# A hybrid decoder layer on one core: its prologue by column halves of two modulation chunks

## The chip, the core and the metric

The kernel runs on one core of a Trainium2 chip. Five engines work side by side, each through its own list of instructions in order, and meet only at semaphores: TensorE (PE in the rows; PEld is its weight load), VectorE (DVE), ScalarE (ACT), GpSimd (POOL) and SyncE (SP), which here issues the DMAs. The metric is the device time of one execution in microseconds (us), lower is better.

## What is computed

One decoder layer in float32 on 1024 tokens of 1024 channels: a SwiGLU FFN, a token mixer and a second FFN, each behind an RMS norm whose output is scaled and shifted by vectors worked out from a conditioning vector c. The change touches the way into the first FFN:

```
c_act = silu(c)
mod = c_act @ w_ada + b_ada            # 9 chunks of 1024: sh1, sc1, gt1, sh2, ...
u = rmsnorm(h, ffn1_norm) * (1 + sc1) + sh1
h = h + 0.5 * gt1 * swiglu(u, ffn1_w_in, ffn1_w_out)
h = h + gt2 * token_mixer(...)
h = h + 0.5 * gt3 * swiglu(...)
out = rmsnorm(h, final_norm)
```

## The kernel before

The state h lies with channels on partitions: 8 pieces k of 128 channels, each in two token halves hf of 512. A product in float32 is made of three products of rounded operands (function `three`): high weight by high input, high by low, low by high. So each weight and each input is split: ACT copies the high part into a narrower format, and DVE or POOL subtracts to get the low part (`w_lo`, and `b_low`, `t`, `b` for inputs; buffer numbers are left out of names in rows).

**Prologue.** SP issues the loads in order: eight x tiles, the small vectors, then `ada_full`: for each of the two chunks sh1 and sc1 eight row tiles of 128x1024 (512 KB each), and then the first three FFN weight units into `w_raw`. Meanwhile PE turns x into h, ACT takes the sum of squares of each token and from it the root `x_rs`, and POOL multiplies the identity by the roots (`root_diag`). PE multiplies the x tiles by these diagonals, which gives x times its root, turned, in 16 groups that ACT copies to `unf`. DVE adds up `c_act[k]` times row tile k over 8 tiles, for chunk 0 and then chunk 1, 1024 columns wide (`chunk`, L1752 and L1755). PE sums each result over the partitions by products with ones (`column_sums`, L2469), DVE adds the bias (L1776) and makes `scale_c` (L1782).

**First norm.** For the 16 pieces (hf, k), first all k of half 0: DVE (even k, L1837) or ACT (odd k) scales and shifts `unf` in place, ACT copies the high part, DVE (even, L1843) or POOL (odd, L1053) subtracts the low part.

**First two tiles of the FFN** (`classic`, L2420). Tile 0 has units 0 and 1 (gate and up columns), tile 1 units 2 and 3. Each unit has for each half 8 steps (one per k) of `three` on 512 tokens: 64 steps in all, the first of them waiting piece by piece for the norm. There are three weight slots, so unit 3 is loaded into the slot of unit 0 and split after unit 0 has been used.

**All further tiles** (`fast_tile`, L2522) take 7 products on half-size blocks in place of 8. Their inputs are sums and differences of the four blocks of u: the token sums, four subtractions for each of four piece numbers i (`token_sums`; DVE does i = 0 to 2, L1898 to L1903, POOL i = 3, L1099 to L1104). ACT splits the results (L1276), DVE and POOL take the low parts (L1882, L1090). The tile's own seven weight blocks are made and split by POOL, in order (`tile_sums`, `tile_lows`: L1114 to L1133, low parts L1032), and PE waits for each in turn. The second of the seven products is the one with the sum T2.

The second FFN is the same code, but its norm has another form, which the change takes over: the root of 512 tokens stands spread over all partitions in PSUM (`ms_bank`), and one DVE instruction per piece multiplies it by scale and h (`un_of`, L1803); the shift is added by ACT with the high copy and by DVE with the subtraction (`low_of`, L1811).

All order is written out by hand in each engine's list; no planner decides it.

## Time and profile before

| | us |
|---|---|
| time before, median of 3 runs (lowest to highest) | 2187.25 (2186.45 to 2191.62) |
| the profiled execution: its own time | 2190.72 |
| its span from first to last instruction | 2188.9 |
| PE busy | 2145.5 (98%) |
| POOL busy | 1307.0 (60%) |
| DVE busy | 1300.4 (59%) |
| ACT busy | 816.1 (37%) |

Busy time says only that PE works nearly all the time; in the first 45 us it does not. Times in rows are from the span's start. The profiled execution lies 3.5 us above the median, so differences read from its rows are put onto the median.

### The profile page before, as it was taken

What the parts mean: (1) busy time and instruction counts of PE and PEld (TensorE: products, weight loads), DVE (VectorE), ACT (ScalarE), POOL (GpSimd) and SP (SyncE); (2) the same over time, 40 slices, a digit from 0 to 9 for tenths busy, and PEclk for the clock granted to TensorE, in tenths of its full rate; (3) what the DMA queues carried; (4) which work ended last, traced back from release to release, by engine and by line L of the source; (5) the groups of instructions that cost most, each with busy time, mean ns of one, the idle gap of its engine ahead of it and who ended that gap; (6) DMA issues with size and microseconds to landing.
All of it is one profiled execution on the core that took longest, in us unless ns stands there. A gap on an engine that the chain in (4) does not pass through costs nothing.

```text
span 2188.9 us, 28168 instructions
## 1 busy us (share of the span) xinstructions
PE 2145.5 (98%) x10363; PEld 1762.0 (80%) x10363; DVE 1300.4 (59%) x1987; ACT 816.1 (37%) x1521; POOL 1307.0 (60%) x1042
## 2 busy tenths in 40 slices
PE   7999999999999999999999999999999999999998
PEld 6878888877888777778888888888778888888887
DVE  6956676668956327666666111243955444459956
ACT  7422222234445414355555110023533323244444
POOL 6887878778965432322212333336878878769942
PEclk9999999999999999999999999999999999999999
DMA  7155555558333410011111113111153333356333
GB/s 280 55 167 166 176 165 161 174 189 283 92 101 93 144 49 2 1 40 39 30 30 39 39 48 126 50 49 46 40 172 111 116 101 116 101 203 210 97 101 116
DMA packets 224154, 236.28 MB, mean 108 GB/s; under 512 B 9983, under 2 KB 154514, under 8 KB 223762
## 3 DMA queue, kind: packets, MB, share of 16 engines
q1 hardware_dynamic: 223874, 234.23, 33.6%
q8 instruction: 83, 1.36, 0.3%
q14 instruction: 53, 0.43, 0.1%
q10 hardware_dynamic: 144, 0.26, 0.0%
HBM read 185.69 MB, written 48.76 MB: 107 GB/s over the span
## 4 chain that ended last, share of the span: by engine, by line
PE 60%; DVE 12%; POOL 12%; DMA 7%; issue 4%; ACT 3%; SPq 2%; DVEq 0%; ACTq 0%; POOLq 0%
PE ps L2522 15%; PE ps L2420 14%; PE ps L2629 13%; PE ps L2483 12%; POOL w_lo L1032 6%; DMA ada_half<-in_w_ada 3%; DMA w_raw<-in_ffn_w_in 3%; DVE x_op L1958 2%; POOL w_raw L1133 1%; PE ps L2830 1%; SPq L800 1%; POOL w_raw L1115 1%; POOL s_raw L1114 1%; POOL w_raw L1118 1%; PE ps L2717 1%
## 5 line engine op out<-in xcount | busy, mean ns | idle before, releaser
L2522 PE MATMUL ps<-t,w_hi 128*128 128x512 f32 x1280 | 396.9, 391 | 4.5 <-POOL w_lo L1032 3.2
L1032 POOL TENSOR_TENSOR w_lo<-w_raw,w_hi 128x512 fp32r<-128x512 f32 x240 | 349.2, 1466 | 63.1 <-ACT w_hi L1299 62.4
L2629 PE MATMUL ps<-x_op,w_hi 128*128 128x512 f32 x1208 | 373.9, 390 | 3.4 <-DVE x_op L1958 2.8
L999 POOL TENSOR_SCALAR w_hi<-w_raw 128x1024 fp32r<-128x1024 f32 x55 | 59.1, 1075 | 445.2 <-PE ps L2420 270.0
L1299 ACT ACTIVATE w_hi<-w_raw 128x512 fp32r<-128x512 f32 x240 | 142.9, 624 | 398.7 <-POOL w_raw L1118 181.6
L2522 PEld LDWEIGHTS ps<-t,w_hi 128*128 128x128 f32 x1280 | 238.6, 188 | 59.4 <-POOL w_lo L1032 4.2
L2629 PEld LDWEIGHTS ps<-x_op,w_hi 128*128 128x128 f32 x1208 | 225.9, 188 | 54.6 <-issue 4.2
L1032 POOL TENSOR_TENSOR w_lo<-q,w_hi 128x512 fp32r<-128x512 f32 x132 | 199.2, 1518 | 103.0 <-ACT w_hi L1299 103.0
L2522 PE MATMUL ps<-t,w_lo 128*128 128x512 f32 x640 | 249.2, 389 | 0.0
L2629 PE MATMUL ps<-x_op,w_lo 128*128 128x512 f32 x604 | 235.0, 389 | 0.0
L1958 DVE TENSOR_TENSOR x_op<-x_raw,x_op 128x512 fp32r<-128x512 f32 x154 | 184.8, 1214 | 74.5 <-ACT x_op L1309 73.6
L2522 PE MATMUL ps<-b_low,w_hi 128*128 128x512 f32 x640 | 198.0, 391 | 4.1 <-ACT bufs L1383 2.3
L1771 DVE SCALAR_TENSOR_TENSOR ada_acc<-ada_half,c_act,ada_acc 128x512 f32<-128x512 f32 x98 | 116.2, 1197 | 133.9 <-DMA ada_half<-in_w_ada 133.9
L1309 ACT ACTIVATE x_op<-x_raw 128x512 fp32r<-128x512 f32 x154 | 97.3, 632 | 222.0 <-PE ps L2629 200.1
L1005 POOL TENSOR_TENSOR w_lo<-w_raw,w_hi 128x512 fp32r<-128x512 f32 x124 | 169.9, 1392 | 9.3 <-ACT w_hi L1342 4.2
L2420 PE MATMUL ps<-u_hi,w_hi 128*128 128x512 f32 x384 | 156.5, 408 | 2.1 <-ACT far L1509 1.0
L2420 PE MATMUL ps<-u_lo,w_hi 128*128 128x512 f32 x384 | 150.7, 392 | 0.0
L2420 PE MATMUL ps<-u_hi,w_lo 128*128 128x512 f32 x384 | 150.6, 392 | 0.0
L2522 PEld LDWEIGHTS ps<-b_low,w_hi 128*128 128x128 f32 x640 | 119.5, 188 | 31.9 <-ACT bufs L1383 4.4
L2522 PEld LDWEIGHTS ps<-t,w_lo 128*128 128x128 f32 x640 | 120.1, 188 | 25.3
L2629 PEld LDWEIGHTS ps<-x_op,w_lo 128*128 128x128 f32 x604 | 113.4, 188 | 23.5
L2522 PE MATMUL ps<-b_low,w_lo 128*128 128x512 f32 x320 | 124.6, 389 | 0.0
(319 smaller groups left out, 4271.2 us busy)
## 6 DMA issues: line engine op xcount, KB each, us to landing
w_raw<-in_ffn_w_in SPq DMA_DIRECT2D x88, 512.0 KB, 4.1
hid_dram<-hid_raw SPq DMA_DIRECT2D x154, 256.0 KB, 5.2
x_raw<-hid_dram SPq DMA_DIRECT2D x154, 256.0 KB, 2.7
ada_half<-in_w_ada SPq DMA_DIRECT2D x112, 256.0 KB, 2.8
w_raw<-in_w_in SPq DMA_DIRECT2D x41, 512.0 KB, 3.9
q<-in_ffn_w_out SPq DMA_DIRECT2D x6, 1536.0 KB, 9.4
ada_full<-in_w_ada SPq DMA_DIRECT2D x16, 512.0 KB, 13.3
q<-in_ffn_w_out SPq DMA_DIRECT2D x2, 2816.0 KB, 14.6
```

Source lines behind the costliest of these rows:

```text
L800: sp.dma_start(hid_dram[what, t // 2], hid_raw[:, what, :]).then_inc(hid_out, 16)
L999: nc.gpsimd.tensor_scalar(w_hi[:, slot, :], w_raw[:, slot, :], 1.0, 0.0, ALU.mult, ALU.add).then_inc(w_high, 1)
L1005: low_ = nc.gpsimd.tensor_tensor(w_lo[:, slot, half(c)], w_raw[:, slot, half(c)], w_hi[:, slot, half(c)].bitcast(F32), ALU.subtract)
L1032: nc.gpsimd.tensor_tensor(lo, src, hi.bitcast(F32), ALU.subtract).then_inc(hs_ready, 1)
L1299: nc.scalar.activation(hs_place(n)[0], src, ACT.Copy).then_inc(wa_high, 1)
L1309: nc.scalar.activation(x_op[:, n % 3, 0, :], x_raw[:, n % 4, :], ACT.Copy).then_inc(x_high, 1)
L1771: nc.vector.scalar_tensor_tensor(acc, ada_half[:, c, :], c_act[:, k:k + 1], acc, ALU.mult, ALU.add).then_inc(half_used, 1)
L1958: nc.vector.tensor_tensor(x_op[:, n % 3, 1, :], x_raw[:, n % 4, :], x_op[:, n % 3, 0, :].bitcast(F32), ALU.subtract).then_inc(x_ready, 1)
L2420: mm = nc.tensor.matmul(out_, w[i], x[j], start=(start and q == 0), stop=(stop and q == 2))
L2483: mm = nc.tensor.matmul(ps[bank + hf][:], w[:, slot, c], u[:, hf, k, :], start=(k == 0 and u is u_hi and w is w_hi), stop=(k == KT - 1 and ...
L2522: mm = nc.tensor.matmul(ps[bank][:], w[i], x[:, k, :], start=(first and k == 0 and q == 0), stop=(k == 3 and q == 2), skip_group_check=True)
L2629: mm = nc.tensor.matmul(ps[down_bank(p) + m][:], w[:, tile(m)], x_op[:, n % 3, x, :], start=(p in (0, 1, 3) and k == 0 and q == 0), stop=( ...
```

## The change

The row tiles of chunks sh1 and sc1 are loaded, added up and summed in two column halves of 512. The 16 loads of the first half (`ada_early`, 256 KB each, both chunks of a row tile together) come ahead of the first three weight units, the 16 of the second half (`ada_late`) behind them. DVE's order becomes: accumulate half 0 for both chunks, its bias and scale, the norm of k = 0 to 3 in both token halves, accumulate half 1, its bias and scale, the norm of k = 4 to 7. PE does the first four steps of units 0 and 1 (both halves) and of unit 2 (half 0), then the column sums of half 1, then unit 2's four steps of half 1; the rest of `classic` skips what is done.

The roots are spread in the form of the second FFN: ACT (no longer POOL) makes `root_diag`, PE multiplies it by a matrix of ones into PSUM (8 products), and the 16 groups of x times diagonals on PE with ACT's 16 copies to `unf` are gone. All three first weight units are copied by ACT before the norm, and POOL takes unit 2's low part inside the norm instead of behind it. Reloads of slots 0 and 1 wait for the low parts of all three units. Names of semaphores are shared to save some, and counts in later waits rise by constants.

```diff
+            def ada_first(m, k, c):
+                sp.dma_start(ada_part(m, k, c), a["w_ada"][0][k * P:(k + 1) * P, m * D + c * HALF:m * D + (c + 1) * HALF]
+                             ).then_inc(late_in[k // 2] if c else ada_in[k], 16)
...
                 if f == 0:
+                    for k in range(KT):
+                        for m in range(2):
+                            ada_first(m, k, 0)
                     gate_col(f, 0, 0, None)
                     up_col(f, 1, 0, None)
                     gate_col(f, 2, 1, None)
+                    for k in range(KT):
+                        for m in range(2):
+                            ada_first(m, k, 1)
...
                     first_low(0, 0)
                     first_low(1, 0)
+                    lows(n, 0, (1, 3))
+                    lows(n, 1, (1,))
+                    classic_low(0, 2)
+                    lows(n, 1, (3,))
                     first_low(0, 1)
-                    lows(n, 0, (1,))
                     first_low(1, 1)
-                    lows(n, 0, (3, 5, 7))
+                    lows(n, 0, (5, 7))
+                    lows(n, 1, (5, 7))
...
-            pool.wait_ge(lam_s, 2)
-            for t in range(TT):
-                if t % 4 == 0:
-                    pool.wait_ge(rstd_ready, t // 4 + 1)
-                nc.gpsimd.tensor_scalar(root_diag[:, t, :], ident[:], x_rs[:, t:t + 1], None,
-                                        ALU.mult).then_inc(root_ready, 1)
...
+                act.wait_ge(rstd_ready, hf + 1)
+                for t in range(4 * hf, 4 * hf + 4):
+                    nc.scalar.activation(root_diag[:, t, :], ident[:], ACT.Copy,
+                                         scale=x_rs[:, t:t + 1]).then_inc(root_ready, 1)
...
+            for c in range(3):
+                classic_high(0, c)
+            norm(0)
...
+            def first_chunks(c):
                 for k in range(KT):
-                    piece_ = ada_full[:, KT * m + k, :]
-                    dve.wait_ge(ada_in[m * KT // 2 + k // 2], 32)
-                    if k == 0:
-                        nc.vector.tensor_scalar(acc, piece_, c_act[:, 0:1], None, ALU.mult).then_inc(ada_used, 1)
-                    else:
-                        dve.wait_ge(ada_used, KT * m + k)
-                        nc.vector.scalar_tensor_tensor(acc, piece_, c_act[:, k:k + 1], acc,
-                                                       ALU.mult, ALU.add).then_inc(ada_used, 1)
+                    if c == 0:
+                        dve.wait_ge(ada_in[k], 32)
+                    elif k % 2 == 0:
+                        dve.wait_ge(late_in[k // 2], LATE_IN)
+                    for m in range(2):
+                        acc = ada_acc01[m][:, half(c)]
+                        if k == 0:
+                            nc.vector.tensor_scalar(acc, ada_part(m, k, c), c_act[:, 0:1], None, ALU.mult).then_inc(ada_used, 1)
+                        else:
+                            dve.wait_ge(ada_used, 2 * KT * c + 2 * k + m - 1)
+                            nc.vector.scalar_tensor_tensor(acc, ada_part(m, k, c), c_act[:, k:k + 1], acc,
+                                                           ALU.mult, ALU.add).then_inc(ada_used, 1)
+            def first_mods(c):
+                four = slice(4 * c, 4 * c + 4)
+                dve.wait_ge(ada_sum, c + 1)
+                for m in range(2):
+                    nc.vector.tensor_tensor(mod[:, m * KT + 4 * c:m * KT + 4 * c + 4], sum_cols(m, c)[:, four],
+                                            vecT[:, m * KT + 4 * c:m * KT + 4 * c + 4],
+                                            ALU.add).then_inc(mod_ready if c else part_ready, 1)
+                if c:
+                    dve.wait_ge(mod_ready, 2)
+                else:
+                    dve.wait_ge(part_ready, PART_READY + 2)
+                nc.vector.scalar_tensor_tensor(scale_c[:, 0, four], mod[:, KT + 4 * c:KT + 4 * c + 4], 1.0,
+                                               fm("ffn1_norm")[:, four], ALU.add, ALU.mult).then_inc(scale_ready, 1)
+                dve.wait_ge(scale_ready, c + 1)
...
+            def first_norm(c):
+                for i in range(8 * c, 8 * c + 9):
+                    if i < 8 * c + 8:
+                        un_of(0, i)
+                    if i % 2:
+                        low_of(0, i - 1)
...
-            chunk(0)
+            first_chunks(0)
+            first_mods(0)
+            first_norm(0)
+            first_chunks(1)
+            first_mods(1)
+            first_norm(1)
...
-            chunk(1)
-            chunk_out(0)
-            chunk_out(1)
-            scale(0, "ffn1_norm")
-            first_norm()
...
+            def first_sums(c):
+                pe.wait_ge(ada_used, 2 * KT * (c + 1))
+                for m in range(2):
+                    for j in range(4 * c, 4 * c + 4):
+                        mm = nc.tensor.matmul(sum_cols(m, c)[:, j:j + 1], ada_acc01[m][:, tile(j)], ones[:, 0:1],
+                                              start=True, stop=True)
+                mm.then_inc(ada_sum, 1)
...
+            def first_quarters():
+                pe.wait_ge(hs_ready, 2)
+                for hf in range(2):
+                    for k in range(4):
+                        for i in range(2):
+                            classic_step(0, 0, hf, i, k)
+                pe.wait_ge(hs_ready, 4)
+                for hf in range(2):
+                    if hf == 1:
+                        first_sums(1)
+                        pe.wait_ge(mod_ready, 2)
+                    for k in range(4):
+                        classic_step(0, 1, hf, 0, k)
...
+                        if f == 0 and k < 4 and (t, i) != (1, 1):
+                            continue
...
+            for hf in range(2):
+                pe.wait_ge(root_ready, 4 * hf + 4)
+                for t in range(4 * hf, 4 * hf + 4):
+                    mm = nc.tensor.matmul(ps[2 + hf][:, tile(t % 4)], ones[:], root_diag[:, t, :], start=True, stop=True)
+                mm.then_inc(x_t, 1)
+            pe.wait_ge(vecT_ready, 1)
+            pe.wait_ge(lam_e, 1)
+            first_sums(0)
+            pe.wait_ge(h_act, H_ACT)
+            pe.wait_ge(h_dve, H_DVE)
```

On DVE, the prologue from the first accumulation to the second norm piece stood so before (`ada_full` are the loaded row tiles, `ada_acc` the two accumulators):

```order
L1752 TENSOR_SCALAR ada_acc<-ada_full,c_act 128x1024
L1755 SCALAR_TENSOR_TENSOR ada_acc<-ada_full,c_act,ada_acc 128x1024 x7
L2390 TENSOR_TENSOR lams<-lams 128x1
L2392 TENSOR_SCALAR lams<-lams 128x1
L1752 TENSOR_SCALAR ada_acc<-ada_full,c_act 128x1024
L1755 SCALAR_TENSOR_TENSOR ada_acc<-ada_full,c_act,ada_acc 128x1024 x7
L1776 TENSOR_TENSOR mod<-ps,vecT 128x8 x2
L1782 SCALAR_TENSOR_TENSOR scale_c<-mod,vecT 128x8
L1837 TENSOR_SCALAR unf<-unf,scale_c,mod 128x512 x2
L1843 TENSOR_TENSOR b_low<-unf,b_low 128x512
```

The same place on DVE now, up to the scale of the second half:

```order
L1741 TENSOR_SCALAR ada_acc<-ada_early,c_act 128x512 x2
L1744 SCALAR_TENSOR_TENSOR ada_acc<-ada_early,c_act,ada_acc 128x512 x14
L1752 TENSOR_TENSOR mod<-ps,vecT 128x4 x2
L1759 SCALAR_TENSOR_TENSOR scale_c<-mod,vecT 128x4
L1812 SCALAR_TENSOR_TENSOR unf<-ps,scale_c,h 128x512 x2
L1820 SCALAR_TENSOR_TENSOR b_low<-unf,mod,b_low 128x512
...
L1741 TENSOR_SCALAR ada_acc<-ada_late,c_act 128x512 x2
L1744 SCALAR_TENSOR_TENSOR ada_acc<-ada_late,c_act,ada_acc 128x512 x14
L1752 TENSOR_TENSOR mod<-ps,vecT 128x4 x2
L1759 SCALAR_TENSOR_TENSOR scale_c<-mod,vecT 128x4
```

The second 16 accumulations moved behind eight norm pieces (of which two lines stand here), and the sums, bias and scale come twice.

On POOL, the work from the end of the masks to the token sums stood so before (the first line is the roots' diagonals, `w_lo` low parts of weight units by halves, `b_low`, `t` and `b` low parts of the norm):

```order
L1160 TENSOR_SCALAR root_diag<-ident,x_rs 128x128 x8
L1020 TENSOR_TENSOR w_lo<-w_raw,w_hi 128x512 x3
L1053 TENSOR_TENSOR b_low<-unf,b_low 128x512
L1020 TENSOR_TENSOR w_lo<-w_raw,w_hi 128x512
L1053 TENSOR_TENSOR b_low<-unf,b_low 128x512 x3
L1053 TENSOR_TENSOR t<-unf,t 128x512 x2
L1053 TENSOR_TENSOR b<-unf,b 128x512 x2
L1005 TENSOR_TENSOR w_lo<-w_raw,w_hi 128x512 x2
L1099 TENSOR_TENSOR unf<-unf 128x512
```

and stands so now:

```order
L1029 TENSOR_TENSOR w_lo<-w_raw,w_hi 128x512 x2
L1060 TENSOR_TENSOR b_low<-unf,b_low 128x512 x2
L1060 TENSOR_TENSOR t<-unf,t 128x512
L1014 TENSOR_TENSOR w_lo<-w_raw,w_hi 128x512 x2
L1060 TENSOR_TENSOR t<-unf,t 128x512
L1029 TENSOR_TENSOR w_lo<-w_raw,w_hi 128x512 x2
L1060 TENSOR_TENSOR b_low<-unf,b_low 128x512 x2
L1060 TENSOR_TENSOR b<-unf,b 128x512 x2
L1109 TENSOR_TENSOR unf<-unf 128x512
```

Unit 2's two halves (L1014) moved ahead of the fourth norm piece, two halves of units 0 and 1 (L1029) between fourth and fifth, and nothing but norm pieces is left ahead of the token sums.

## Rows read from the trace of the kernel before

**Rows 1.** the page of the profile, its first line
```profile
span 2188.9 us, 28168 instructions
```

**Rows 2.** timeline of VectorE: start us, duration us, then line, operation, tiles, count
```profile
17.70 0.85 DVE L1752 TENSOR_SCALAR ada_acc<-ada_full,c_act 128x1024 f32<-128x1024 f32 x1 [2.47 <-DMA ada_full<-in_w_ada]
...
20.16 8.23 DVE L1755 SCALAR_TENSOR_TENSOR ada_acc<-ada_full,c_act,ada_acc 128x1024 f32<-128x1024 f32 x6 [0.20 <-DMA ada_full<-in_w_ada]
...
41.16 0.17 DVE L1776 TENSOR_TENSOR mod<-ps,vecT 128x8 f32<-128x8 f32 x1 [1.96 <-PE ps L2469]
...
42.26 1.84 DVE L1837 TENSOR_SCALAR unf<-unf,scale_c,mod 128x512 f32<-128x512 f32 x2
...
47.66 1.50 DVE L1837 TENSOR_SCALAR unf<-unf,scale_c,mod 128x512 f32<-128x512 f32 x1
...
62.06 1.75 DVE L1898 TENSOR_TENSOR unf<-unf 128x512 f32<-128x512 f32 x1
...
78.16 1.28 DVE L1926 TENSOR_TENSOR hid_raw<-bufs,ps 128x512 f32<-128x512 f32 x2
...
105.70 0.48 DVE L1767 TENSOR_SCALAR ada_acc<-ada_half,c_act 128x512 f32<-128x512 f32 x1
```

**Rows 3.** timeline of GpSimd around its token sums and first low weights
```profile
61.96 3.00 POOL L1005 TENSOR_TENSOR w_lo<-w_raw,w_hi 128x512 fp32r<-128x512 f32 x2
...
71.73 3.44 POOL L1005 TENSOR_TENSOR w_lo<-w_raw,w_hi 128x512 fp32r<-128x512 f32 x2
...
91.99 3.44 POOL L1032 TENSOR_TENSOR w_lo<-w_raw,w_hi 128x512 fp32r<-128x512 f32 x2
```

**Rows 4.** timeline of TensorE, first 100 us
```profile
16.59 3.65 PE L3001 MATMUL ps<-ident,x_tile 128*128 128x128 f32 x16 [3.01 <-ACT h L1668]
...
39.18 1.95 PE L2469 MATMUL ps<-ones,ada_acc 128*128 128x1 f32 x16
45.27 1.19 PE L2420 MATMUL ps<-b_low,w_hi 128*128 128x512 f32 x2 [4.14 <-DVE b_low L1843]
...
94.39 0.62 PE L2522 MATMUL ps<-t,w_hi 128*128 128x512 f32 x2
```

**Rows 5.** timeline of TensorE, first fast tile
```profile
106.04 0.70 PE L2522 MATMUL ps<-t,w_hi 128*128 128x512 f32 x2 [0.60 <-DVE bufs L1978]
```

**Rows 6.** timeline of the second FFN: VectorE
```profile
1535.29 1.41 DVE L1803 SCALAR_TENSOR_TENSOR unf<-ps,scale_c,h 128x512 f32<-128x512 f32 x2 [3.22 <-ACT ps L1216]
...
1543.80 1.11 DVE L1811 SCALAR_TENSOR_TENSOR b<-unf,mod,b 128x512 fp32r<-128x512 f32 x1
...
1545.02 0.69 DVE L1905 TENSOR_TENSOR unf<-unf 128x512 f32<-128x512 f32 x1
...
1559.10 1.27 DVE L1926 TENSOR_TENSOR hid_raw<-bufs,ps 128x512 f32<-128x512 f32 x2
```

**Rows 7.** timeline of the second FFN: TensorE
```profile
1575.38 0.70 PE L2522 MATMUL ps<-t,w_hi 128*128 128x512 f32 x2 [1.27 <-POOL w_lo L1032]
```

**Rows 8.** timeline of the second FFN: GpSimd
```profile
1534.24 2.54 POOL L1005 TENSOR_TENSOR w_lo<-w_raw,w_hi 128x512 fp32r<-128x512 f32 x2
```

**Rows 9.** one line's instructions: duration ns min/median/max, first and last start
```profile
L1803 DVE SCALAR_TENSOR_TENSOR unf<-ps,scale_c,h x16: 734/740/751, 1517.9 to 1542.9; 128x512 f32<-128x512 f32 x16
```

**Rows 10.** busy time by stretch; last three columns: granted clock, DMA share, GB/s
```profile
40.00:50.00 10.00, 5.86 (x22) 4.83 (x22) 7.65 (x9) 6.95 (x12) 6.83 (x6) 0.69 0.01 2
```

**Rows 11.** the same view, other stretches
```profile
18.00:30.00 12.00, 11.05 (x86) 10.08 (x84) 11.02 (x12) 11.10 (x24) 8.36 (x7) 0.92 1.03 409
34.00:39.00 5.00, 5.00 (x46) 4.90 (x44) 4.69 (x4) 3.82 (x7) 0.03 (x1) 1.00 1.15 299
508.00:514.00 6.00, 6.00 (x28) 4.92 (x28) 3.89 (x3) 2.41 (x5) 6.00 (x5) 1.00 1.05 406
```

**Rows 12.** timeline of ScalarE
```profile
25.24 0.15 ACT L1708 ACTIVATE lams<-ps 128x2 f32<-128x2 f32 x1
```

**Rows 13.** timeline of ScalarE, a copy of 128 columns
```profile
700.29 0.30 ACT L1228 ACTIVATE w_hi<-w_raw 128x128 fp32r<-128x128 f32 x1
```

More of the change, by code:

```diff
@@ L504, in x_copied, with ada_part @@
                 engine.wait_ge(h_act, i // 2 + 1 if i < TT else i - 3)
-        def x_group(i):
-            return (i // 2, i % 2) if i < 2 * TT else (4 * (i // 8 - 2) + i % 8 // 2, i % 2)
+        def ada_part(m, k, c):
+            return ada_early[:, m * KT + k, :] if c == 0 else ada_late[m][:, k, :]
         by_half = [(hf, k) for hf in range(2) for k in range(KT)]
+        by_quarter = [(hf, 4 * kg + j) for kg in range(2) for hf in range(2) for j in range(4)]
         LATE = KT - SLOTS
@@ L545, in piece @@
         def piece(n, hf, k):
[L547 removed]
+            return 8 * (k // 4) + 4 * hf + k % 4 if n == 0 else (2 * n + hf) * KT + k
         def out_res(m, hf):
@@ L897, in _ @@
                 sp.dma_start(lamv[0:1, j, :], a[name]).then_inc(lam_in, 16)
-            for m in range(2):
-                for k in range(KT):
-                    ada_whole(m, k)
             ffn(0)
@@ L1239, in norm @@
             def norm(n, first=0, last=2 * KT):
-                for hf, k in by_half[first:last]:
+                for hf, k in (by_half if n else by_quarter)[first:last]:
                     if n == 1 and (hf, k) == (0, 2):
@@ L2459, in first_units @@
                 mm.then_inc(unit_done, 1)
[L2461 to L2467 removed]
+            def first_sums(c):
[5 more added lines that the diff above has]
+                mm.then_inc(ada_sum, 1)
+            def column_sums(m):
+                pe.wait_ge(half_used, 2 * KT * (m - 1))
                 for j in range(KT):
[L2469 removed]
+                    mm = nc.tensor.matmul(sum_cols(m)[:, j:j + 1], ada_acc[:, tile(j)], ones[:, 0:1], start=True, stop=True)
                 mm.then_inc(ada_sum, 1)
@@ L2486, in project, with classic_step @@
                 return mm
+            def classic_step(f, t, hf, i, k):
+                unit = 2 * t + i
+                if t == 0 or (f == 0 and i == 0 and k < 4):
+                    j = piece(2 * f, hf, k)
+                    pe.wait_ge(ulo_pool if k % 2 else ulo_dve, j // 2 + 1)
+                hi, lo = block_of(hf, k // 4)
+                mm = three(ps[4 - 4 * t + 2 * i + hf][:],
+                           (w_hi[:, unit % SLOTS, tile(k)], w_lo[:, unit % SLOTS, tile(k)]),
+                           (hi[:, k % 4, :], lo[:, k % 4, :]), k == 0, k == KT - 1)
+                if k == KT - 1:
+                    if hf == (1, 0)[t]:
+                        mm.then_inc(hs_used, 2)
+                    else:
+                        mm.then_inc(classic_done, 1)
@@ L2983, in _ @@
             pe.wait_ge(const_ready, 4)
-            for i in range(4 * TT):
-                t, kg = x_group(i)
+            for i in range(2 * TT):
+                t, kg = i // 2, i % 2
                 if i == 5:
```

151 lines of the change are left out of this document (41 added, 110 removed).

## Prediction

> **What bounds the kernel now.** I read the page first: a span of 2188.9 us [rows 1], almost all of it PE at work. The change lies in the first 100 us, so I went on to the timelines of the engines there, then to the same place in the second FFN, which already has the norm that the change takes over.
>
> PE's first FFN step starts at 45.27, after 4.14 us of waiting for the first norm piece [rows 4]. This start looks like the bound, but what PE does between 45 and 94 is 64 steps that it has to do at some time before the first fast tile, and the question is what releases that tile. The reader is to see that DVE runs from 17.70 without a break: sixteen accumulations, norm, then from 62.06 the token sums, which end when the next line starts at 78.16 [rows 2]. The first product of the fast tile starts at 94.39, with no wait named [rows 4], but POOL's first low weight for it was done only at 91.99 + 3.44/2 = 93.7 [rows 3], 0.7 earlier. In the second FFN PE does stand and wait for that same weight, 1.27 us [rows 7]: there the token sums end at 1559.10 [rows 6] and the product starts at 1575.38, 16.3 later; in the first it is 94.39 - 78.16 = 16.2. At 106.04 PE waits again, 0.60 us, for DVE [rows 5]. So the chain through DVE's and POOL's work carries the stage, PE follows it by less than a microsecond, and behind it nothing changes in the code. The number to work out is E, the end of DVE's token sums: 78.16 now. The kernel's end moves with it.
>
> **The change, step by step.**
>
> *Loads.* DVE's first accumulation waited for two row tiles of 512 KB; it now waits for two halves, 0.52 MB instead of 1.05. The loads run at 409 GB/s with rows of 4 KB, and at 406 elsewhere with rows of 2 KB, the new row length; a stretch with 512-byte rows has 299 [rows 11]. I take 2 KB rows as full rate. The 0.52 MB less are 0.52 / 0.408 = 1.28 us, so the first accumulation starts at 17.70 - 1.3 = 16.4. The same number of bytes comes in as many microseconds, only in 32 issues and not 16. The bound from the other side is 299 GB/s for all halves (rival 3).
>
> *First half's accumulations.* 16 instructions of 128x512. Six of 1024 took 8.23, 1.37 each [rows 2], so two of 512 take the same; the first two are tensor_scalars, 0.48 each [rows 2]. 0.95 + 7 x 1.36 = 10.5: they end at 26.9. Loads bring 0.52 MB each 1.28 us, so DVE stays the slower. Nothing of POOL's reading work lies beside this.
>
> *Roots.* ACT's scalar root runs until 25.24 and a little after [rows 12]; the eight diagonals are copies of 128 columns, 0.30 us at most and started 0.20 apart [rows 13], 2 x 0.9, in place of POOL's eight. PE's eight products by ones are of the size of its transposes, 16 in 3.65 [rows 4], so 1.8 at that clock, and lie ahead of the column sums. From ACT's 25.4 + 1.8 = 27.2 the last four end near 28.3; removed are PE's 16 groups and ACT's 16 copies, which lay beside DVE's accumulations and cost nothing, so their going brings nothing. If the roots were late it would cost up to 1 us.
>
> *Column sums, bias, scale.* 16 one-column products took 1.95 [rows 4] after busy work. PE will have had gaps; at the 0.23 of an early transpose [rows 4] it would be 3.65. I take 2.5 behind the 28.3 of the roots: 30.8, then 0.6 for bias and scale (from 41.16 to 42.26 it is 1.1 for both halves [rows 2], with waits). The first norm piece starts at U = 31.4, against 42.26: 10.9 earlier.
>
> *First eight norm pieces.* The second FFN's last eight take from 1535.29 to 1543.80 + 1.11 = 1544.91, 9.6 us [rows 6]. The multiplying instruction reads its root from PSUM and is not slowed by POOL: sixteen lie between 734 and 751 ns [rows 9], where before a scaling of the same width took 1.50 beside POOL [rows 2]. 9.6 (bounds 8.8 and 10.2): 41.0. The late halves, 4.2 MB behind 4.2 of first halves and three weight units of 0.52 (these at 299), are in at 15.1 + 10.3 + 5.3 + 10.3 = 41.0, pair by pair from 33 on, so they are not waited for.
>
> *Second half's accumulations.* This is where I expect the gain to go. They have two SBUF inputs on DVE, as POOL's subtractions do, and at this place POOL still has five: two halves of unit 2, a norm piece, two halves of units 0 and 1 (the order rows above). Rows show what two such streams do: POOL's halves take 3.44 for two, 1.72 each, beside DVE's work, and 3.00, 1.50 each, at 61.96 where DVE's token sums take 1.75 [rows 2, 3]; alone they take 2.54, 1.27 each [rows 8]. Each pair advances together, one of each in 1.50 to 1.70. So five accumulations go at 2 x 1.50 + 3 x 1.70 = 8.1, and eleven at 0.67, 7.4: 15.5, against 10.3 if nothing is beside them and 17 if more of POOL's is. They end at 56.5. Before, all sixteen wide ones ran where POOL had no such work.
>
> The Trainium skill ("SBUF — State Buffer", section "SBUF: two separate sides") says that the port pair of DVE and GpSimd is an exclusive lock, held for a whole instruction, and that a DVE instruction with two SBUF inputs needs it. The trace agrees in kind: by full blocking a pair would take 1.27 + 0.67 = 1.94, an estimate by which five pairs are 9.7 in place of 8.1 and the time is 2195.1; the rows' 1.50 to 1.70 are used.
>
> *Second column sums.* PE has 24 of its 64 first steps on the first four pieces and then nothing until the second sums. The 64, with what stands between them, took 94.39 - 45.27 = 49.1 [rows 4], 0.77 each; so 24 are 18.5, from 33.5 (one piece after U) to about 51 or 52, and PE then idles some 5 us. After its 4.14 us wait its clock in 40 to 50 is 0.69 of full, a mix of the two levels 1.2 and 2.4 GHz [rows 10]. Hence 3.0 for the sums (1.95 to 3.65) and 0.6 for bias and scale: 60.1. These 3.6 are paid a second time by DVE, which has nothing else at this place in its order.
>
> *Second eight pieces*, 9.6: 69.75; small vectors 0.5: 70.25. *Token sums*: 14.1 in the second FFN, 1545.02 to 1559.10 [rows 6], 16.1 before in the first, 62.06 to 78.16, with two of POOL's weight halves beside them [rows 2, 3]. One pair of these is now ahead of the norm pieces, as in the second FFN, so 14.1. E = 84.35.
>
> *The sum.* 10.9 earlier into the norm; then +15.5 +3.6 new in the way; the norm and the token sums before took 78.16 - 42.26 = 35.9, now 9.6 + 9.6 + 0.5 + 14.1 = 33.8, 2.1 less. -10.9 + 19.1 - 2.1 = 6.1 (6.2 unrounded): E goes from 78.16 to 84.35. PE's own side: unit 3's low halves run beside token sums on POOL to about 70.25 + 7 x 1.7 = 82; PE's twenty steps behind them, at 0.77, bring it to 97.4, while the chain gives 84.35 + 16.2 = 100.5. The chain binds, by 3 us. The profiled execution has 2190.72 beside the median 2187.25, so I add to the median: 2187.25 + 6.2 = 2193.5. That is 0.28% more, and 0.3% (6.6 us) is about what a measurement of this kernel can tell from no change.
>
> **Rivals.**
>
> 1. *The accumulations do not collide* (the other side: not slower). If POOL's five are through by 41 us, the sixteen take 10.3, not 15.5; with PE not idle long, its sums take 2.0: E is 84.35 - 5.2 - 1.0 = 78.1, and the time 2187.3. It decides when POOL's third norm piece is given to it before about 38 us. For it: POOL has no diagonals left to make and its weights are in early. Against it: its order has the halves behind norm pieces that come at DVE's pace from U on, and each of its instructions is 1.27 even alone. Chance 0.22, with 0.05 of it a gain over 0.3%.
> 2. *PE's restart binds too* (slower by more). If the token sums take 16.1 as before and both column sums 3.65, E is 84.35 + 2.0 + 1.2 + 0.65 = 88.2: +10, 2197. PE's own steps behind unit 3 decide from the point where its low halves end later than 85, and would give the same. For it: the same stage had 16.1 beside POOL's halves. Against it: one pair of them moved. Chance 0.20.
> 3. *256 KB loads run slower.* At 299 GB/s the first 4.2 MB take 14.0, not 10.3: +3.7, to 2197. Against it: 406 with 2 KB rows. Chance 0.05.
>
> **How the numbers follow.** The forecast, +6.2, has 0.50, with its own range of 2190.5 to 2196.5: 12.5 to 15.5 to 17 for the accumulations and half a microsecond on either side elsewhere. The bound of 0.3% is 2193.8, in its middle: 0.26 within, 0.24 above. Rival 1 is within but for 0.05 faster: 0.17. Rivals 2 and 3 are above: 0.25. The remaining 0.03 I put within. Faster 0.05, same 0.46, slower 0.49. The range takes rival 1's centre and the upper one's: 2187.0 to 2199.5.
>
> **What the changed profile would show.** The start of PE's first FFN step near 33.5, not 45; if it is later, the roots or the column sums were late. DVE's second sixteen accumulations beginning near 41, the first five or so at 1.5 to 1.7 and the rest at 0.67: all at 0.67 is rival 1. PE idle before the second column sums, some 5 us. Multiplying instructions at 0.74. Token sums from 70 to 84, and the fast tile's first product near 100, waiting for POOL's low weight. The prediction is wrong if that product follows something other than the token sums by 16 us, for example because PE arrives with its steps done earlier and a different DVE order of the weights' low parts releases it.

## The result, and the profile after

| | us |
|---|---|
| before, median of 5 runs | 2187.25 |
| after, median of 5 runs (lowest to highest) | 2197.88 (2194.46 to 2199.47) |
| ratio to before, 95% interval | 1.0039 [1.0028, 1.0050] |

The change made the kernel slower by 0.39%, 8.5 us, and the interval reaches from 6 to 11 us. The medians differ by 10.6, which lies at the upper end of that interval. The predicted 2193.5 lay in the right direction and too low; 2197.88 is inside the range (2187.0 to 2199.5) but above the forecast's own 2190.5 to 2196.5, near the 2197 of rivals 2 and 3. All ratios in this document leave out one execution of the kernel before, which took 3509.74 us at a granted clock of 0.57. The profiled execution after took 2197.26 us:

```profile
span 2195.5 us, 27938 instructions
```

The timeline of VectorE after answers to [rows 2]. Columns are start, duration, engine, line, operation, tiles, count, and in brackets the idle time ahead of the row with what ended it.

```profile
16.35 0.88 DVE L1741 TENSOR_SCALAR ada_acc<-ada_early,c_act 128x512 f32<-128x512 f32 x2 [1.15 <-DMA ada_early<-in_w_ada]
17.60 9.58 DVE L1744 SCALAR_TENSOR_TENSOR ada_acc<-ada_early,c_act,ada_acc 128x512 f32<-128x512 f32 x14 [0.36 <-DMA ada_early<-in_w_ada]
33.05 0.23 DVE L1752 TENSOR_TENSOR mod<-ps,vecT 128x4 f32<-128x4 f32 x2 [5.87 <-PE ps L2464]
...
33.51 1.41 DVE L1812 SCALAR_TENSOR_TENSOR unf<-ps,scale_c,h 128x512 f32<-128x512 f32 x2
...
43.02 2.94 DVE L1741 TENSOR_SCALAR ada_acc<-ada_late,c_act 128x512 f32<-128x512 f32 x2
45.89 12.47 DVE L1744 SCALAR_TENSOR_TENSOR ada_acc<-ada_late,c_act,ada_acc 128x512 f32<-128x512 f32 x14
62.02 0.23 DVE L1752 TENSOR_TENSOR mod<-ps,vecT 128x4 f32<-128x4 f32 x2 [3.67 <-PE ps L2464]
...
62.48 1.41 DVE L1812 SCALAR_TENSOR_TENSOR unf<-ps,scale_c,h 128x512 f32<-128x512 f32 x2
...
72.43 0.69 DVE L1903 TENSOR_TENSOR unf<-unf 128x512 f32<-128x512 f32 x1
73.04 1.78 DVE L1904 SCALAR_TENSOR_TENSOR unf<-unf,dsh 128x512 f32<-128x512 f32 x1
...
83.31 1.63 DVE L1901 TENSOR_TENSOR t_raw<-unf 128x512 f32<-128x512 f32 x1
...
87.58 1.28 DVE L1924 TENSOR_TENSOR hid_raw<-bufs,ps 128x512 f32<-128x512 f32 x2
```

DVE stands still twice, 5.87 us ahead of 33.05 and 3.67 ahead of 62.02, both times for column sums by PE; before, it had waited for them once, 1.96 us ahead of 41.16 [rows 2]. The second sixteen accumulations take from 43.02 to 58.36. The first fourteen at 17.60 took 9.58, the same fourteen at 45.89 took 12.47, and the two ahead of them 2.94 where the pair takes 0.88 without company. The token sums end, with the start of the next line, at 87.58; before it was 78.16.

What stands beside the slow ones is in GpSimd's timeline:

```profile
42.51 3.18 POOL L1014 TENSOR_TENSOR w_lo<-w_raw,w_hi 128x512 fp32r<-128x512 f32 x2
45.64 1.47 POOL L1060 TENSOR_TENSOR t<-unf,t 128x512 fp32r<-128x512 f32 x1
47.08 3.44 POOL L1029 TENSOR_TENSOR w_lo<-w_raw,w_hi 128x512 fp32r<-128x512 f32 x2
...
81.03 3.37 POOL L1014 TENSOR_TENSOR w_lo<-w_raw,w_hi 128x512 fp32r<-128x512 f32 x2
```

The first three of these rows are the five subtractions that the prediction named; they end at 50.5. Five accumulations lie beside them and take 8.0 us; the eleven behind that take 7.4, near the forecast's 8.1 and 7.4:

```profile
50.99 7.36 DVE L1744 SCALAR_TENSOR_TENSOR ada_acc<-ada_late,c_act,ada_acc 128x512 f32<-128x512 f32 x11
```

GpSimd's last row, the low part of unit 3, ends at 84.4.

TensorE's timeline answers to [rows 4, 5]:

```profile
27.73 2.08 PE L3026 MATMUL ps<-root_diag,ones 128*128 128x128 f32 x8 [2.69 <-ACT root_diag L1682]
29.60 3.41 PE L2464 MATMUL ps<-ones,ada_acc 128*128 128x1 f32 x16
35.95 1.19 PE L2418 MATMUL ps<-b_low,w_hi 128*128 128x512 f32 x2 [2.94 <-DVE b_low L1820]
...
58.41 3.57 PE L2464 MATMUL ps<-ones,ada_acc 128*128 128x1 f32 x16 [6.33 <-DVE ada_acc L1744]
62.31 1.22 PE L2418 MATMUL ps<-t,w_hi 128*128 128x512 f32 x2 [0.32 <-DVE mod L1752]
...
84.45 0.73 PE L2418 MATMUL ps<-t,w_hi 128*128 128x512 f32 x2 [2.81 <-POOL w_lo L1014]
...
103.27 0.70 PE L2545 MATMUL ps<-t,w_hi 128*128 128x512 f32 x2 [0.58 <-POOL w_lo L1041]
...
115.45 0.70 PE L2545 MATMUL ps<-t,w_hi 128*128 128x512 f32 x2 [1.01 <-DVE bufs L1976]
```

Products of the roots, column sums, first FFN step, second sums: this is the part that PE hands to DVE. The first fast product starts at 103.27, 8.88 later than the 94.39 of before, and waits 0.58 for the same low weight of POOL; the next row that waited, for DVE at 106.04 before [rows 5], stands at 115.45, 9.41 later, and waits for DVE again. PE sat idle 6.33 us ahead of 58.41, and its granted clock shows that (columns as in [rows 10]):

```profile
30.00:40.00 10.00, 7.06 (x25) 6.14 (x25) 6.48 (x12) 6.73 (x10) 3.89 (x4) 0.50 1.05 386
40.00:50.00 10.00, 10.00 (x44) 8.23 (x43) 9.87 (x9) 3.25 (x5) 8.75 (x6) 0.96 0.06 21
...
60.00:70.00 10.00, 9.68 (x32) 7.98 (x32) 7.50 (x13) 6.16 (x9) 2.58 (x2) 0.59 0.00 0
```

At 0.50 PE had its lower level (1.2 of 2.4 GHz) throughout, in 60 to 70 it came from it; between, behind some microseconds of dense steps, it had the upper one.

### The profile page after: what moved, and what is told of

The parts are those of the page before. It is cut to its first block, busy times and chain, and to the rows that moved or that the text cites. A ratio compares the mean times of both kernels' runs of the same rounds, so it can differ in the third digit from the quotient of the medians.

```text
span 2195.5 us, 27938 instructions
## 1 busy us (share of the span) xinstructions
PE 2139.5 (97%) x10251; PEld 1754.6 (80%) x10251; DVE 1302.0 (59%) x2014; ACT 811.0 (37%) x1513; POOL 1293.9 (59%) x1034
## 4 chain that ended last, share of the span: by engine, by line
PE 70%; DVE 10%; POOL 7%; DMA 4%; issue 4%; ACT 4%; SPq 1%; DVEq 0%; POOLq 0%; ACTq 0%
PE ps L2545 21%; PE ps L2652 16%; PE ps L2418 14%; PE ps L2486 12%; POOL w_lo L1041 3%; DMA ada_half<-in_w_ada 2%; DMA w_raw<-in_ffn_w_in 2%; PE ps L2855 1%; DVE x_op L1956 1%; PE ps L2742 1%; DVE h L2193 1%; PE ps L2820 1%; SPq L807 1%; POOL w_raw L1143 1%; ACT h L1551 1%
## 5 line engine op out<-in xcount | busy, mean ns | idle before, releaser
L1956 DVE TENSOR_TENSOR x_op<-x_raw,x_op 128x512 fp32r<-128x512 f32 x154 | 177.1, 1162 | 80.2 <-ACT x_op L1313 79.0
L1014 POOL TENSOR_TENSOR w_lo<-w_raw,w_hi 128x512 fp32r<-128x512 f32 x124 | 170.0, 1391 | 9.3 <-ACT w_hi L1346 4.2
## 6 DMA issues: line engine op xcount, KB each, us to landing
q<-in_ffn_w_out SPq DMA_DIRECT2D x2, 2816.0 KB, 14.1
```

Of the source, the lines that this page charges most:

```text
L1014: low_ = nc.gpsimd.tensor_tensor(w_lo[:, slot, half(c)], w_raw[:, slot, half(c)], w_hi[:, slot, half(c)].bitcast(F32), ALU.subtract)
L1956: nc.vector.tensor_tensor(x_op[:, n % 3, 1, :], x_raw[:, n % 4, :], x_op[:, n % 3, 0, :].bitcast(F32), ALU.subtract).then_inc(x_ready, 1)
```

## Experiments

All compare with the kernel before on the same chip. The first four (GpSimd's halves late, sums first, second wait filled, and "one norm, no filling") ran on one chip without the changed kernel beside them, the others on a second. Stage times are from the profiles: the end of DVE's token sums, and the start of the first fast product, which was 94.39 before. The fifth column is how much later ScalarE's copy of [rows 13] starts, at 700.29 before; it lies at the end of the first FFN, ahead of the mixer. This table stands ahead of the single experiments, since they are read against each other:

| kernel | token sums end | first fast product | later than before | copy at 700.29, later | time, ratio to before |
|---|---|---|---|---|---|
| before | 78.16 | 94.39 | | | |
| one norm, no filling | 80.15 | 96.19 | 1.80 | 2.01 | 1.0029 [1.0018, 1.0040] |
| the same again | 79.94 | 95.98 | 1.59 | 3.34 | 1.0014 [1.0005, 1.0023] |
| one norm, 53 products without use | 80.55 | 96.58 | 2.19 | 0.61 | 1.0006 [0.9997, 1.0015] |
| the same again | 80.36 | 96.39 | 2.00 | 2.70 | 1.0006 [0.9997, 1.0015] |
| one norm, 19 products without use | 79.48 | 97.24 | 2.85 | 1.69 | 1.0027 [1.0018, 1.0035] |
| changed, three amendments | 82.07 | 97.74 | 3.35 | 3.68 | 1.0025 [1.0016, 1.0033] |
| before, delayed by 80 additions | 83.69 | 99.91 | 5.52 | 4.29 | 1.0023 [1.0013, 1.0033] |
| changed, all of PE's waits filled | 84.78 | 100.48 | 6.09 | 5.57 | 1.0032 [1.0020, 1.0044] |
| changed, second wait filled | 85.08 | 100.79 | 6.40 | 6.39 | 1.0042 [1.0028, 1.0056] |
| changed, sums first | 85.44 | 101.14 | 6.75 | 5.53 | 1.0051 [1.0039, 1.0064] |
| changed, GpSimd's halves late | 85.68 | 101.91 | 7.52 | 6.95 | 1.0049 [1.0035, 1.0062] |
| changed | 87.58 | 103.27 | 8.88 | 10.09 | 1.0039 [1.0028, 1.0050] |
| changed, again | 87.77 | 103.44 | 9.05 | 9.42 | 1.0043 [1.0031, 1.0055] |

The reader is to see that the first fast product follows the token sums by 15.7 to 16.2 us in every row but one, that each amendment moves both by about what was asked of it, and that the whole time follows only roughly: its intervals are 4 to 6 us wide. The exception, 17.8, is the kernel with 19 products without use, where PE reached that product later by its own steps. The next product that waits, the one at 106.04 before, follows the token sums more closely still: by 27.85 to 27.89 us in all fourteen profiles but that of the 19 products, where PE comes to it 28.6 behind them without a wait. So the end of the token sums decides there, whatever PE did at the first fast product.

The copy near 700 us shows what is left of a shift when the mixer begins. Two profiles of one kernel differ there by 0.7, 1.3 and 2.1 us, so a difference of 2 us there can be chance:

```profile
710.38 0.29 ACT L1232 ACTIVATE w_hi<-w_raw 128x128 fp32r<-128x128 f32 x1
...
704.58 0.29 ACT L1228 ACTIVATE w_hi<-w_raw 128x128 fp32r<-128x128 f32 x1
```

The first of these lines is from the changed kernel, the second from the kernel before, delayed.

**GpSimd's two halves held back.**

```diff
                     lows(n, 1, (3,))
+                    pool.wait_ge(ada_used, 4 * KT)
                     first_low(0, 1)
```

> Only GpSimd's order is changed: it holds the second halves of units 0 and 1 back until DVE's last accumulation is done. Theory A (each GpSimd subtraction that runs beside DVE's two-input work costs DVE about 1.0 us, and all later work follows DVE): the second sixteen accumulations take 13.3 us in place of 15.3, the second norm starts at 60.5 in place of 62.48, the token sums end at 85.6 in place of 87.58, the first fast product starts at 101.3 in place of 103.27, and the time is 2 us under the changed kernel's. Theory B (the loss is PE's, by its slow clock and its late steps): DVE gains, but the first fast product stays at 103 and the time at 2198.

```profile
46.05 10.38 DVE L1745 SCALAR_TENSOR_TENSOR ada_acc<-ada_late,c_act,ada_acc 128x512 f32<-128x512 f32 x14
...
60.56 1.41 DVE L1813 SCALAR_TENSOR_TENSOR unf<-ps,scale_c,h 128x512 f32<-128x512 f32 x2
...
101.91 0.62 PE L2546 MATMUL ps<-t,w_hi 128*128 128x512 f32 x2
...
113.56 0.70 PE L2546 MATMUL ps<-t,w_hi 128*128 128x512 f32 x2 [0.61 <-DVE bufs L1977]
```

The fourteen took 10.38 in place of 12.47: 2.09 less for two subtractions taken away, so 1.0 for each, as theory A has it. The token sums end 1.9 earlier. But the first fast product, at 101.91, gained only 1.36 and waited no longer for POOL: PE now comes last there, by its own steps. The next product that waits for DVE, at 113.56, has the whole 1.89. The time (1.0049) shows no gain at all; its interval is too wide for 2 us. The copy near 700 us is 2.5 to 3.1 earlier than in the changed kernel's two profiles, little more than those 2.

**Column sums ahead of the second root products.** (ScalarE's small exponential, for which the sums wait, is moved ahead of its last roots as well.)

```diff
...
             for hf in range(2):
+                if hf == 1:
+                    pe.wait_ge(vecT_ready, 1)
+                    pe.wait_ge(lam_e, 1)
+                    first_sums(0)
                 pe.wait_ge(root_ready, 4 * hf + 4)
...
-            pe.wait_ge(vecT_ready, 1)
-            pe.wait_ge(lam_e, 1)
-            first_sums(0)
```

> PE does the first column sums ahead of the second four products of the roots, which are needed only by the fifth norm piece; ScalarE's small exponential is moved ahead of the roots for it. Theory A (the late roots hold up the start of the norm, and each us there is a us at the end): the first norm piece starts near 31.3 in place of 33.51, the token sums end 2 us earlier, near 85.5, the time is 2 us under the changed kernel's. Theory B: the second accumulations then wait for their loads (the last land near 41) and give the 2 us back; the time stays at 2198.

```profile
26.79 3.19 PE L2465 MATMUL ps<-ones,ada_acc 128*128 128x1 f32 x16 [1.79 <-DVE ada_acc L1745]
...
101.14 0.70 PE L2546 MATMUL ps<-t,w_hi 128*128 128x512 f32 x2 [0.88 <-POOL w_lo L1041]
```

The norm started at 31.35, 2.16 earlier, and the first fast product 2.13 earlier. The second accumulations did not wait for loads (12.46 for fourteen, as before this edit): theory B is out. So the roots' last four products, at 27.73 for 2.08 us in the changed kernel, did hold up the start. The whole time again does not show it (1.0051); the copy near 700 us is 3.9 to 4.6 earlier.

**PE's wait ahead of the second sums filled.**

```diff
                     if hf == 1:
+                        for j in range(28):
+                            hi, lo = block_of(1, 0)
+                            nc.tensor.matmul(ps[1][:], w_hi[:, 0, tile(0)], hi[:, 0, :], start=True, stop=True)
                         first_sums(1)
```

> 28 products without use (512 columns each, some 6 us) fill PE's idle time ahead of the second column sums, into a bank that the sums then overwrite. Theory A (the sums lie on the path, and cost 3.57 us because PE sat idle): the sums take 1.95, the second norm starts 1.6 us earlier, near 60.9, and the time is 1.6 us under the changed kernel's. Theory B (the sums' time is not the clock's, but their issue): 3.57 stays and the time with it.

```profile
57.34 1.95 PE L2464 MATMUL ps<-ones,ada_acc 128*128 128x1 f32 x16 [0.18 <-DVE ada_acc L1744]
...
100.79 0.70 PE L2548 MATMUL ps<-t,w_hi 128*128 128x512 f32 x2 [0.21 <-POOL w_lo L1041]
```

With PE busy up to the sums they took 1.95, as [rows 4] had it, not 3.57, and DVE's wait fell from 3.67 to 2.04. The second norm starts at 59.78, 2.70 earlier, and the first fast product 2.48 earlier; 1.06 of both was there from the start, ahead of the edit (the first norm piece stood at 32.45, not 33.51, in this execution, where the last four root products took 1.16 and not 2.08), which leaves 1.6 at the norm and 1.4 at the product. Issue (theory B) is out: the sums' time hangs on what PE did before them. The time, 1.0042, is too coarse for the 1.6 us of theory A.

**All three together** (with 17 products in place of 28, since the wait is shorter).

> The changed kernel with all three amendments: GpSimd's two halves held back behind the accumulations, the first column sums ahead of the second root products, products without use ahead of the second sums. Theory A: the gains add up, 2.1 + 2.2 + 1.6 = 5.9: the token sums end at 81.7, the first fast product starts at 97.4, and the time is 2192. Theory B (behind 2 us another wait takes over, PE's own steps behind unit 3's low part): the first fast product does not come before 100 and the time is 2195 or more.

```profile
54.23 1.95 PE L2466 MATMUL ps<-ones,ada_acc 128*128 128x1 f32 x16 [0.67 <-DVE ada_acc L1746]
...
97.74 0.70 PE L2550 MATMUL ps<-t,w_hi 128*128 128x512 f32 x2 [1.30 <-POOL w_lo L1041]
```

The token sums end at 82.07 and the first fast product starts at 97.74, 5.53 earlier than in the changed kernel: the gains add up, and theory B, which put it at 100 or later, is out. The time, 1.0025, is lower than the changed kernel's 1.0043 on the same chip, by 3.9 us.

**The kernel before, with its norm delayed.**

```diff
             scale(0, "ffn1_norm")
+            for i in range(80):
+                nc.vector.tensor_tensor(ada_acc01[0][:, KT * i:KT * i + KT], sum_cols(0), vecT[:, 0:KT], ALU.add)
             first_norm()
```

> The kernel before, with 80 small additions without use on DVE ahead of its first norm piece, and nothing else changed: a delay of the norm by some 8 us. Theory A (the kernel's end moves with the end of DVE's token sums, whatever delays them): the token sums end and the first fast product start later by the delay, and so does the kernel, us for us: 2187 + 8 = 2195. Theory B (PE has slack behind the norm, the loss of the change is elsewhere): less than half of the delay reaches the end.

```profile
42.83 5.91 DVE L2398 TENSOR_TENSOR ada_acc<-ps,vecT 128x8 f32<-128x8 f32 x80
...
83.69 1.28 DVE L1926 TENSOR_TENSOR hid_raw<-bufs,ps 128x512 f32<-128x512 f32 x2
...
111.56 0.70 PE L2524 MATMUL ps<-t,w_hi 128*128 128x512 f32 x2 [0.61 <-DVE bufs L1978]
```

The 80 additions took 5.91, not 8. The token sums end 5.53 later, the first fast product and the product that waits for DVE 5.52 later, and the kernel 0.23% of 2187.67, 5.0 us, later (2.8 to 7.2). At the copy near 700 us 4.3 of the 5.5 are left. So most of what the token sums end later is at the end of the kernel, with nothing else changed than a delay of the norm. Theory B (less than half, 2.8) lies at the edge of the interval and below the copy's 4.3; theory A fits both, which does not show that it is exactly us for us.

**One norm behind all accumulations.** The cut is undone on DVE; the spread roots, the norm's new form, the half-width loads and the order of norm pieces and of PE's first steps by quarters stay.

```diff
             first_chunks(0)
+            first_chunks(1)
             first_mods(0)
-            first_norm(0)
-            first_chunks(1)
             first_mods(1)
+            first_norm(0)
             first_norm(1)
```

(SP issues all 32 halves ahead of the weights, and PE's second sums stand ahead of its first step.)

> The norm is not cut in two: all 32 accumulations first, both column sums, then the sixteen norm pieces; all 32 half loads come ahead of the weights; the roots stay spread by products with ones. Theory A (the cut costs, by accumulations beside GpSimd's subtractions, 5 us, and by a second wait for the column sums, 4 us; spread roots cost nothing): accumulations end at 38, the norm starts at 42, the token sums end at 77 to 78, the first fast product starts at 93.5 and the time is that of before, 2187 plus or minus 2. Theory C (the spread roots and the DVE form of the norm are what costs): the first fast product stays near 101 to 103, 2196.

```profile
43.49 1.41 DVE L1812 SCALAR_TENSOR_TENSOR unf<-ps,scale_c,h 128x512 f32<-128x512 f32 x2
...
80.15 1.27 DVE L1924 TENSOR_TENSOR hid_raw<-bufs,ps 128x512 f32<-128x512 f32 x2
...
96.19 0.61 PE L2544 MATMUL ps<-t,w_hi 128*128 128x512 f32 x2
```

The token sums end 7.4 earlier than in the changed kernel, and the first fast product starts at 96.19, 7.1 earlier: of the 8.9 the cut costs 7.1. Theory C is out. The expected 77 to 78 was missed by 2: GpSimd's weight halves now lie beside the second half of the norm, whose eight pieces take 11.9 us (53.01 to 64.92) and not 9.6. The time, 1.0029, is 6.3 us above before, 4.5 more than the stage says and outside the 2 us that theory A allowed; the next experiments went after that.

**The same with PE's waits filled**, first too sparingly (6 products ahead of the second root products, 13 ahead of the second sums):

> As the kernel with one norm behind all accumulations, with 19 products without use that fill PE's idle time ahead of the root products and of the second column sums. Theory A: the sums take 1.95 in place of 3.54, the norm starts at 41.9 in place of 43.49, the token sums end at 78.5 in place of 80.15 and the first fast product starts at 94.5, as before the change; the time is 1.6 us under that of the kernel with one norm and less than 3 us above before. Theory C (spread roots and the new norm form cost by themselves): it stays 5 us above before, although the first fast product starts where it did.

```profile
30.88 3.15 PE L3036 MATMUL ps<-ones,ident 128*128 128x128 f32 x26
39.49 3.57 PE L2464 MATMUL ps<-ones,ada_acc 128*128 128x1 f32 x16 [5.47 <-DVE ada_acc L1744]
```

A miss: the first 13 (26 rows) were over at 34.0, since they ran at the upper clock (granted 1.00 from 30 to 34), PE sat idle 5.47, and the sums took 3.57 again. The first fast product stood at 97.24, not 94.5, and the time at 1.0027, 5.9 us above before where theory A had less than 3; theory C's condition, a product where it was before the change, was not met either. Then with 6, 36 and 11 more ahead of the first norm step:

> One norm behind all accumulations as before, but now with enough products without use to bridge PE's wait for the second sums (the 13 of the run before had ended 5.5 us early, and the sums still took 3.57) and its wait for the first norm piece: 6, 36 and 11. Theory A: the sums take 1.95, the norm starts near 42.0, PE's first steps run at full clock, the token sums end near 78.0, the first fast product starts near 94 as before the change, and the time is within 2 us of before. Theory C (the spread roots and the new norm form cost by themselves): the first fast product starts near 94, and the time stays 5 us above before.

```profile
40.40 2.71 PE L2464 MATMUL ps<-ones,ada_acc 128*128 128x1 f32 x16 [1.48 <-DVE ada_acc L1744]
...
96.58 0.62 PE L2544 MATMUL ps<-t,w_hi 128*128 128x512 f32 x2
```

The sums took 2.71, the norm started at 43.92 (the accumulations had waited 1.81 for a load) and the first fast product at 96.58: the stage is no faster than without the filling, and 2.6 behind what theory A expected of it. Yet the time is 1.0006 [0.9997, 1.0015], no change that can be measured, and theory C's 5 us are out. That asked for a direct comparison, on one chip:

> The kernel with one norm once more. In the runs so far its first fast product stood only 1.8 us later than before the change, but its time was 6 us above before on one chip, while the same kernel with PE kept busy stood 2.2 later and was only 1 us above before on another chip. Theory D (a PE that sat idle or at low clock in the first 50 us costs some 4 us more behind the stage, in the mixer's dips of the granted clock): beside each other on one chip the two differ again by 4 us or more although their first fast products start within 1 us of each other. Theory E (it was the chip or chance): they differ by less than 2 us.

> The kernel with one norm and 53 products without use, once more, on the same chip as the one without them. Theory D: the ratio to before is 1.0005 and 4 us or more under that of the kernel without them. Theory E: both are 2 to 3 us above before, as their first fast products say.

The first came to 1.0014 [1.0005, 1.0023], the second to 1.0006: 1.75 us apart, by ratios and by medians. That is under 2, so theory E by the expectation, although the second lies 1.3 us above before and not 2 to 3; a difference of 4 us or more (theory D) is out. The 1.0029 from the first chip was not repeated: one and the same kernel moved by 3 us against the kernel before from one chip to the other.

Where such microseconds come from, two profiles of the one kernel show, whose first fast products stand 0.2 us apart and whose times are 2187.9 and 2195.23. Busy time by stretch, the granted clock is the third number from the end; the first fence is the quicker execution, the second the slower one:

```profile
740.00:750.00 10.00, 10.00 (x45) 8.11 (x44) 3.52 (x6) 8.63 (x16) 9.05 (x8) 1.00 0.38 105
...
820.00:830.00 10.00, 10.00 (x72) 8.19 (x72) 8.14 (x47) 3.52 (x10) 2.70 (x10) 0.85 0.00 0
```

```profile
740.00:750.00 10.00, 10.00 (x33) 7.46 (x33) 0.82 (x2) 7.60 (x14) 9.38 (x9) 0.72 0.30 81
...
820.00:830.00 10.00, 8.66 (x46) 7.10 (x47) 7.58 (x38) 3.54 (x11) 3.76 (x12) 0.66 0.20 53
```

In the mixer the clock falls, in the one to 0.85 for ten microseconds, in the other to 0.72 and 0.66. Matched rows of ScalarE are 2.1 us apart at 741 (its row at 741.43 in the one is at 743.53 in the other), 6.7 at 827, and 6.75 from there to 1581. What decides the length of the fall was not found. It is no property of the change: the kernel before has it too, and its profiled execution, 3.5 above its median, has 0.73 in 820 to 830.

**All of PE's waits filled in the changed kernel** (6, 11 and 28).

> The changed kernel, with products without use in each of PE's waits up to the second sums: 6 ahead of the second root products, 11 ahead of the first norm step, 28 ahead of the second sums. Both sums then take 1.95: the second norm starts 3 us earlier than in the changed kernel, near 59.4, and the first fast product near 100.2. Theory E (the time follows the first fast product alone): 5.8 above before. Theory D (the idle PE costs more behind the stage): 3 above before.

```profile
29.19 1.84 PE L2464 MATMUL ps<-ones,ada_acc 128*128 128x1 f32 x16
...
57.02 1.95 PE L2464 MATMUL ps<-ones,ada_acc 128*128 128x1 f32 x16 [0.51 <-DVE ada_acc L1744]
...
100.48 0.70 PE L2548 MATMUL ps<-t,w_hi 128*128 128x512 f32 x2 [0.52 <-POOL w_lo L1041]
```

Both sums near 1.9; second norm at 59.46, first fast product at 100.48, 2.8 earlier than in the changed kernel. The time is 1.0032, 7.0 above before (4.4 to 9.6): theory E's 5.8 lies inside that interval, theory D's 3 does not. The changed kernel **again** spread as expected:

> The changed kernel once more, beside the three others of this call. It tells how far the time of one and the same program spreads, against which the experiments' gains of 2 us have to be seen. Theory A: the stage up to the first fast product repeats to within 1.5 us (103.3 and the token sums' end at 87.6), while the whole time spreads over some 5 us by what happens behind it, in the mixer, where the granted clock has dips of different length in the profiles so far. Median 2197.9 plus or minus 1.5.

Its median was 2197.93 (2194.3 to 2199.33), its first fast product 103.44, 0.17 from the first time.

## Why the prediction was right, and what was mis-sized

*What counts.* Right. The end of the token sums carries the stage: the product that waits for DVE follows it by 27.85 to 27.89 us in thirteen profiles, and of the delayed kernel's 5.5 us 4.3 were left at 700 us and 5.0 (2.8 to 7.2) at the end. The prediction read the chain at the first fast product, to which PE comes without a wait in the kernel before; the product behind it, at 106.04, is the better place. DVE did not run "without a break" before either: it waited 1.96 us for the column sums. PE's earlier first step (35.95 in place of 45.27, 33.5 forecast) brought nothing.

*Loads and first accumulations.* 16.35 against 16.4, end at 27.18 against 26.9. Rival 3 is out: 256 KB loads did not slow.

*Roots and first sums.* This is the term that was mis-sized most. The norm began at 33.51, not 31.4. ScalarE's second four diagonals ended at 27.7, not 27.2:

```profile
26.40 1.28 ACT L1682 ACTIVATE root_diag<-ident,x_rs 128x128 f32<-128x128 f32 x4
```

The prediction counted a product by ones as one row of 0.23; it has two rows, so the last four took 2.08 and ended at 29.8, not 28.3. The sums then took 3.41 at the lower clock, not 2.5. Sums first (2.1 us) and filled waits show both parts. The prediction's "up to 1 us" for late roots was too low a bound.

*First eight pieces.* 9.5 against 9.6, and the multiplying instruction, with 740 ns in the median, is not slowed:

```profile
L1812 DVE SCALAR_TENSOR_TENSOR unf<-ps,scale_c,h x32: 734/740/751, 33.5 to 1549.9; 128x512 f32<-128x512 f32 x32
```

*Second accumulations.* 15.3 against 15.5, for the stated reason: two subtractions fewer gave 2.1. Rival 1 (no collision) is out. The rows give 1.47 for each of the first two pairs (2.94) and 1.70 for the three behind them (from 45.89 to 50.99). The Trainium skill's rule of an exclusive lock ("SBUF — State Buffer", section "SBUF: two separate sides"), taken by itself, gave an estimate of 1.94 for a pair; the measurement stays below it.

*Second sums.* 4.1 (58.36 to 62.48) against 3.6, with PE idle 6.3 against 5: right in kind, 0.5 too little.

*Second eight pieces, small vectors.* 9.95 against 10.1.

*Token sums.* 15.15 against 14.1. Of DVE's twelve instructions here seven have one of GpSimd's subtractions beside them and take 1.63 to 1.78, five take 0.68 to 0.75. In the second FFN, from which the 14.1 was read, GpSimd's last ones ran past DVE's end and six were slow; before, in the first, eight. Rival 2's 16.1 was too much. Its other part, both sums at the lower clock, was nearly right (3.41 and 3.57 against 3.65).

Together: 2.1 + 0.5 + 1.05 and the small differences (-0.4) are the 3.2 by which 87.58 exceeds 84.35. The stage's +8.9 to 9.4 agrees with the time's +8.5 (6 to 11). That the range held was owed to rival 2, whose 2197 it took in: the forecast's own terms, with half a microsecond on either side, did not reach 2197.88, and of rival 2's conditions the slow sums came true, and half of its longer token sums; the rest came from the root products, which no rival had.

*PE's own side.* It was forecast 3 us ahead of the chain and came 0.58 ahead: unit 3's low part ended at 84.4, not 82, the twenty steps took 15.4 as forecast, but four more of the fast tile's first block (2.7 us) stand ahead of the product and were left out. So the two were nearly level. That is why holding back GpSimd's halves gave 1.36 at this product, and the whole 1.9 only at the next one that waits.

*Where the loss lies.* Of 8.9 us at the first fast product, one norm takes back 7.1; at the copy near 700 us it leaves 2.0 to 3.3 of 9.4 to 10.1. The three amendments take back 5.5 and leave 3.35 (3.7 near 700 us), with three subtractions still beside the accumulations and the sums still waited for twice. The spread roots and the new norm form cost no more than the 1.3 to 2.4 by which the token sums of the kernels with one norm still end later, in which GpSimd's halves beside the norm lie too; what each of them costs alone was not measured. None of these kernels beats the one before; the best, one norm with filled waits, is level with it.

## What to carry to other kernels

Starting the follow-up work early helps only if the engine that carries the stage does less or waits less; here DVE got the same work, a second wait for PE, and subtractions on GpSimd beside accumulations that had had none. Work that two engines pass back and forth pays its hand-over at each pass, and PE, idle before the pass, did its part here at its lower clock. Where a change is worth a few microseconds in one stage, read it at a fixed row behind that stage, best at one that waits for the engine in question: here such a row repeated within 0.2 us in three pairs of profiles of one kernel, though one execution stood 1.06 early from its start on, while whole times spread over 5.

## What was not expected of the hardware

One subtraction on GpSimd cost DVE's accumulations 0.8 to 1.0 us, whether they read one tile from SBUF (a pair of tensor_scalars 2.94 in place of 0.88) or two (14 in 12.47, 10.38 and 9.58 with three, one and none beside them). And the mixer's falls of the granted clock, more than 600 us behind the change, make 4.6 us of difference between two executions of one kernel.
